# DeltaNet and ConvFFN block on eight cores: first scale by rows, late modulation sums over three stages, q's norm and part of the second inversions inside the chain

### What is the reference?

```
def reference(x, c, ctx, c_ctx, ...):
    h, hc = x, ctx
    for i in range(2):
        sh1, sc1, gt1, sh2, sc2, gt2 = split(silu(c) @ ada_w[i] + ada_b[i], 6)
        hin = rms_norm(h, norm_mix_w[i]) * (1 + sc1) + sh1
        if i == 0:
            csh1, csc1, ... = split(silu(c_ctx) @ ada_w[0] + ada_b[0], 6)
            hcin = rms_norm(hc, norm_mix_w[0]) * (1 + csc1) + csh1
            y = deltanet_mixer(hin, hcin, ...)
        else:
            y = pool_mixer(hin, pool_w_grp, pool_scale)
        h = h + gt1 * y
        h = h + gt2 * conv_ffn(rms_norm(h, norm_ffn_w[i]) * (1 + sc2) + sh2, ...)
    return h

def deltanet_mixer(...):
    # p = h @ w_in; q, k, v = silu(dw_conv(p[..., :3*1024])); q, k = l2norm(q), l2norm(k)
    # S_t = exp(g_t) (I - beta_t k_t k_t^T) S_{t-1} + beta_t k_t v_t^T;  o_t = S_t^T q_t / sqrt(dk), both directions
    # y = (rms_norm(o_f + o_b) * silu(z)) @ w_out

def conv_ffn(h, w_gate, w_up, conv_w, conv_b, w_down):
    return (silu(dw_conv(h @ w_gate, conv_w) + conv_b) * (h @ w_up)) @ w_down
```

### What was edited?

The first stage's scale is computed as rows: the conditioning vectors (two columns) are the stationary operand and 256 weight columns move, 32 products; ScalarE copies the rows, and 8 small products turn them into columns. The first two of the four loads of that matrix go ahead of the first weight units, and the second half of the scale is turned inside the first projection. The gates' weight is kept at 32 columns. The 80 late reductions are split as 40 in the projections (units 3 to 10), 16 in the chain and 24 in the ConvFFN of layer 0, where 24 tiles of 512 KB are loaded among the weights. The gates' cumulative sums move from the last piece of unit 2 to the middle of unit 3. The window's products use six PSUM banks in place of two. q's squares, sums, logarithm and exponential go into units 0 to 3 of the chain. Of the 33 steps of the second set of inversions, 14 stay before the meeting and 19 go into the first units. The second store and the fourth load of inversion blocks move from before the chain to unit 3, and GpSimd's clearing for unit 0 ahead of the meeting.

```diff
-LATE0 = KT + 44
+LATE0, LATE1 = 40, 56
...
+        gwh, gwl = sb("gates_hi", KT * G0, gw_at, F32R), sb("gates_lo", KT * G0, gw_at + 4 * KT * G0, F32R)
...
+        stage = lambda n: (astg if n < LATE0 else astc if n < LATE1 else astf)[n % NSTG]
...
-            if (v, i) == (2, 2):
+            if (v, i) == (3, 1):
...
-        def proj_first_pe(pe):
+        def proj_first_pe(pe, columns):
             pe.wait_ge(w_lo, 2)
             for k in range(KT):
+                if k == 1:
+                    columns(2)
+                    columns(3)
                 pe.wait_ge(n_lo, k + 1)
                 for v in range(2):
                     for i, (o, w) in enumerate(PIECES):
-                        for n, (wt, lo) in enumerate(((wh, 0), (wh, 1), (wl, 0))):
+                        for n, (wt, lo) in enumerate(((gwh, 0), (gwh, 1), (gwl, 0)) if v == 0 else ((wh[1], 0), (wh[1], 1), (wl[1], 0))):
                             x = (pxlv if lo else pxhv)[:, k, o:o + w]
-                            mm = pe.matmul(bank(3 * v + i, w), wt[v][:, k * P:(k + 1) * P], x, start=k == 0 and n == 0, stop=k == KT - 1 and n == 2)
+                            m = P if v else G0
+                            mm = pe.matmul(ps[0:m, (3 * v + i) * HALF:(3 * v + i) * HALF + w], wt[:, k * m:(k + 1) * m], x, start=k == 0 and n == 0, stop=k == KT - 1 and n == 2)
...
+        NWB = 6
...
-            need(pe, wq_pad, t - 1)
+            need(pe, wq_pad, t - NWB + 1)
             n, off = (WINW, 0) if i < HEADS else (WN, HALO)
             for k in range(KT):
-                mm = pe.matmul(bank(t % 2, n), wqb[t % NQB][:, k * P:(k + 1) * P], hinv[:, k, off:off + n], start=k == 0, stop=k == KT - 1)
+                mm = pe.matmul(bank(t % NWB, n), wqb[t % NQB][:, k * P:(k + 1) * P], hinv[:, k, off:off + n], start=k == 0, stop=k == KT - 1)
             mm.then_inc(wq_made, 1)
-            if t == NWU - 1:
-                pe.wait_ge(wq_sq, 1)
-                for j, (o, w) in enumerate(RP):
-                    mm = pe.matmul(bank(2 + j, w), ones, qsq[:, o:o + w], start=True, stop=True)
-                mm.then_inc(wq_sum, 1)
...
+        def q_squared(act):
+            act.wait_ge(wq_silu, 1)
+            act.activation(qsq[:, 0:HEADS * WN], q_all, ACT.Square).then_inc(wq_sq, 1)
+
+        def q_summed(pe, j):
+            pe.wait_ge(wq_sq, 1)
+            o, w = RP[j]
+            pe.matmul(bank(6, w), ones, qsq[:, o:o + w], start=True, stop=True).then_inc(wq_sum, 1)
+
+        def q_logged(act, j):
+            act.wait_ge(wq_sum, j + 1)
+            o, w = RP[j]
+            want(act, LNEXP)
+            act.activation(qsq[:, o:o + w], bank(6, w), ACT.Ln, bias=sc(C_EPS)).then_inc(ln_read, 1)
+
+        def q_root(act):
+            act.wait_ge(ln_read, 6)
+            want(act, LNEXP)
+            act.activation(qsq[:, 0:HEADS * WN], qsq[:, 0:HEADS * WN], ACT.Exp, scale=-0.5).then_inc(wq_rs, 1)
...
+        Q_UNITS = (1, 2, 3)
...
-            pool.wait_ge(c_loaded[r], loaded(n))
             if u not in REST_U:
+                pool.wait_ge(c_loaded[r], loaded(n))
...
+            if n in Q_UNITS:
+                q_summed(pe, Q_UNITS.index(n))
+                keys_turned()
+                pe.wait_ge(ln_read, 3 + Q_UNITS.index(n) + 1)
...
+        LATE_LAG = NGU + 1
...
+                if L == 0 and j > 1:
+                    late_dve(dve, LATE1 + j - 2)
             hidden(FT - 1)
             for m in range(KT):
+                if L == 0 and LATE1 + FT - 2 + m < NLATE:
+                    late_dve(dve, LATE1 + FT - 2 + m)
...
-        late_slot = lambda v: range(0, KT) if v == 0 else range(KT + 5 * (v - 2), min(KT + 5 * (v - 1), LATE0)) if 2 <= v < 11 else range(0)
-        LATE_N = [1, 1, 2, 2, 0, 1, 1, 2, 3, 4, 4, 3, 1, 1, 2]
-        INV_AT = [(2, 8), (4, 6), (4, 6), (2, 1), (1, 6), (4, 4), (4, 4), (4, 4), (2, 0)] + [(0, 0)] * 6
+        LATE_V = [0, 0, 0] + [5] * 8 + [0] * 7
+        late_slot = lambda v: range(sum(LATE_V[:v]), sum(LATE_V[:v + 1]))
+        assert sum(LATE_V) == LATE0
+        LATE_N = [0, 0, 0, 2, 1, 1, 1, 1, 2, 2, 3, 2, 0, 1, 0]
+        INV_AT = [(4, 4), (4, 4), (4, 3), (4, 5), (5, 5), (5, 5), (4, 5), (4, 4), (4, 4), (4, 4)] + [(0, 0)] * 5
         INV_SLOT = {(14, 1): (0, 3), (14, 2): (3, 8), (15, 0): (8, 12), (15, 1): (12, 16), (15, 2): (16, 21), (16, 0): (21, 25), (16, 1): (25, 29), (16, 2): (29, BLK + 1)}
-        INV_WIN = (BLK + 1, 2 * (BLK + 1))
-        INV_N = [2 * (BLK + 1) + sum(map(sum, INV_AT[:n])) for n in range(16)]
+        INV_WIN = [BLK + 1 + x for x in (0, 4, 6, 8, 10, 14)]
+        INV_N = [INV_WIN[-1] + sum(map(sum, INV_AT[:n])) for n in range(16)]
         assert INV_N[15] == 4 * (BLK + 1)
         late_n = lambda n: LATE0 + sum(LATE_N[:n])
-        assert late_n(len(CHAIN)) == NLATE
+        assert late_n(len(CHAIN)) == LATE1
...
-            load_unit(sp, 0)
-            load_unit(sp, 1)
             for i in range(KT // 2):
+                if i == 2:
+                    load_unit(sp, 0)
+                    load_unit(sp, 1)
                 sp.dma_start(adac[i][:, :].rearrange("p (h k c) -> p h k c", h=2, k=4),
-                             ada_c[:, :, :, 2 * P * i:2 * P * (i + 1)].rearrange("h k p c -> p h k c")).then_inc(adac_loaded[i // 2], 16)
+                             ada_c[:, :, :, 2 * P * i:2 * P * (i + 1)].rearrange("h k p c -> p h k c")).then_inc(adac_loaded[i], 16)
...
-            inv_store(sp, 1)
-            blk_load(sp, 3)
             sp.wait_ge(phase_end, 4 * 1)
             for n in range(len(CHAIN)):
+                if n == 3:
+                    inv_store(sp, 1)
+                    blk_load(sp, 3)
                 if n in (6, 10):
                     inv_store(sp, n // 4 + 1)
                 if 2 <= n + 1 < len(CHAIN):
                     chain_load(sp, n + 1)
-                for b in range(LATE0 if n == 0 else late_n(n - 1) + NSTG, min(late_n(n) + NSTG, NLATE)):
+                for b in range(LATE0 if n == 0 else late_n(n - 1) + NSTG, min(late_n(n) + NSTG, LATE1)):
...
+            for n in range(LATE1, LATE1 + NSTG):
+                late_load(sp, n)
             for i in range(NGU, P_GU[0] + FT):
                 pair_load(sp, i)
+                if i - LATE_LAG >= NSTG:
+                    late_load(sp, LATE1 + i - LATE_LAG)
+            for n in range(LATE1 + P_GU[0] + FT - LATE_LAG, NLATE):
...
-            meet(pool, 1)
+            all_stored(pool, 2 * HEADS)
+            pool.wait_ge(s_["kk_made"], 2 * NU)
             for t in (SA, SB):
                 pool.memset(t[:, :], 0.0).then_inc(zeroed, 1)
             pool.wait_ge(zeroed, 6)
-            for n in range(len(CHAIN)):
+            chain_pool(pool, 0)
+            meet(pool, 1)
+            for n in range(1, len(CHAIN)):
...
+            cut_hi(act, 0)
+            row_copy(0)
+            cut_hi(act, 1)
+            row_copy(1)
...
-            for k in range(3):
-                scaled(k)
+            scaled(0)
             scales(0)
+            scaled(1)
+            for u in range(2):
+                cut_lo(dve, u)
...
-            inv_run(dve, ichain, INV_WIN[0], INV_WIN[0] + 12)
+            inv_run(dve, ichain, INV_WIN[0], INV_WIN[1])
             for i in range(0, HEADS, 2):
                 win_dve(dve, i, wchain)
-                inv_run(dve, ichain, INV_WIN[0] + 12 + 5 * (i // 2), INV_WIN[0] + 17 + 5 * (i // 2))
-            inv_run(dve, ichain, INV_WIN[0] + 32, INV_WIN[1])
-            q_scaled(dve)
+                inv_run(dve, ichain, INV_WIN[i // 2 + 1], INV_WIN[i // 2 + 2])
             meet(dve, 1)
 
             def spare(n, place):
 
+                if (n, place) == (Q_UNITS[-1] + 1, 1):
+                    q_scaled(dve)
...
+            late_added(LATE1, NLATE, ((2, 1, 4, C_NFFN),))
...
-            for m in range(KT):
-                pe.wait_ge(adac_loaded[m // 4], 32)
+
+            def rows(i):
+                pe.wait_ge(adac_loaded[i], 16)
                 for k in range(KT):
-                    o = k * 2 * P + (m % 2) * P
-                    mm = pe.matmul(ps[:, (6 + m // 4) * HALF + 2 * (m % 4):(6 + m // 4) * HALF + 2 * (m % 4) + 2], adac[m // 2][:, o:o + P], sc(C_SILU + 2 * k, 2),
-                                   start=k == 0, stop=k == KT - 1)
-                if m % 4 == 3:
+                    mm = pe.matmul(ps[0:2, ROW_AT[i]:ROW_AT[i] + 2 * P], sc(C_SILU + 2 * k, 2), adac[i][:, 2 * P * k:2 * P * (k + 1)], start=k == 0, stop=k == KT - 1)
+                mm.then_inc(ada_rows, 1)
+
+            def columns(i):
+                pe.wait_ge(ada_copied, i + 1)
+                for m in (2 * i, 2 * i + 1):
+                    o = 7 * HALF + 2 * m
+                    mm = pe.matmul(ps[:, o:o + 2], mrow[:, m * P:(m + 1) * P], ident[0:2, 0:2], start=True, stop=True)
+                if i % 2:
                     mm.then_inc(ada_made, 1)
-            proj_first_pe(pe)
+
+            rows(0)
+            rows(1)
+            columns(0)
+            columns(1)
```

(74 more changed lines are left out.)

60 lines of the change are left out of this document (27 added, 33 removed).

### What did one profiled run look like?

The page is one execution under the profiler, slowest core; times in us unless marked ns, Lnnn a source line. Parts: engine busy times, 40 slices in busy tenths (PEclk is TensorE's granted clock), DMA queues, the critical chain, the costliest instruction groups (busy, mean ns, idle before and its releaser), DMA issues.

```text
span 1086.8 us, 15952 instructions; the slowest of 8 cores (1072.5 to 1086.8 us)
## 1 busy us (share of the span) xinstructions
PE 928.1 (85%) x6238; PEld 869.7 (80%) x6238; DVE 665.3 (61%) x1188; ACT 442.6 (41%) x840; POOL 77.6 (7%) x85
## 2 busy tenths in 40 slices
PE   1799689999978787874698999699779999779998
PEld 0399578888868676864698999699679999779998
DVE  3947899989845698893688997555232320443310
ACT  2435337687535554214365677442211120121100
POOL 0300111211200000101001000000000000000000
PEclk9959889999988988988799999899899999889999
DMA  9922747876597778886867768872898828838833
GB/s 266 324 58 57 234 116 224 248 244 197 169 238 222 212 191 250 260 286 134 211 148 217 219 173 247 246 242 79 251 339 313 265 75 288 331 120 305 274 106 129
DMA packets 147122, 231.15 MB, mean 213 GB/s; under 512 B 51631, under 2 KB 103975, under 8 KB 144999
## 3 DMA queue, kind: packets, MB, share of 16 engines
q1 hardware_dynamic: 144743, 221.74, 66.8%
q10 hardware_dynamic: 2304, 8.39, 2.6%
HBM read 204.70 MB, written 25.39 MB: 212 GB/s over the span
## 4 chain that ended last, share of the span: by engine, by line
PE 54%; DMA 16%; DVE 14%; SPq 10%; issue 4%; ACT 2%; DVEq 0%; ACTq 0%; PEldq 0%
PE ps L508 14%; PE ps L1155 8%; PE ps L1142 8%; PE ps L1146 8%; SPq L728 3%; DMA wgu<-w_units_in 3%; PE ps L1621 2%; DMA adac<-ada_c_in 2%; PE ps L944 2%; DMA invt_scratch<-invt 2%; PE ps L518 2%; PE ps L771 2%; SPq L832 2%; DMA k<-k_scratch 2%; DMA invt_scratch<-invtb 1%
## 5 line engine op out<-in xcount | busy, mean ns | idle before, releaser
L508 PE MATMUL ps<-pxh,wh 128*128 128x446 f32 (+1 forms) x360 | 141.6, 393 | 3.5 <-POOL wl L379 3.5
L508 PE MATMUL ps<-pxl,wh 128*128 128x446 f32 (+1 forms) x360 | 134.0, 372 | 0.0
L508 PE MATMUL ps<-pxh,wl 128*128 128x446 f32 (+1 forms) x360 | 133.6, 371 | 0.0
L596 DVE SCALAR_TENSOR_TENSOR acc<-pad,small,acc 128x1332 f32<-128x1332 f32 x64 | 120.9, 1889 | 2.2 <-ACT acc L561 0.5
L1142 PE MATMUL ps<-wide,wgu 128*128 128x148 f32 (+1 forms) x704 | 94.6, 289 | 11.8 <-DVE wide L1126 9.9
L1142 PEld LDWEIGHTS ps<-wide,wgu 128*128 128x128 f32 x704 | 90.1, 197 | 12.5 <-DVE wide L1126 10.4
L1146 PE MATMUL ps<-wide,wgu 128*128 128x148 f32 (+1 forms) x704 | 90.9, 282 | 0.0
L1146 PEld LDWEIGHTS ps<-wide,wgu 128*128 128x128 f32 x704 | 87.0, 191 | 0.0
L1155 PE MATMUL ps<-hid,wdn 128*128 128x148 f32 (+1 forms) x704 | 84.1, 282 | 1.0 <-issue 1.0
L1155 PEld LDWEIGHTS ps<-hid,wdn 128*128 128x128 f32 x704 | 83.7, 191 | 1.4 <-issue 1.4
L1185 DVE TENSOR_SCALAR facc<-fpad,small 128x148 f32<-128x148 f32 (+1 forms) x44 | 12.8, 292 | 116.3 <-ACT fpad L1165 116.3
(11 more groups left out here) (248 smaller groups left out, 1752.1 us busy)
## 6 DMA issues: line engine op xcount, KB each, us to landing
wgu<-w_units_in SPq DMA_DIRECT2D x49, 1024.0 KB, 6.1
astg<-ada_t_in SPq DMA_DIRECT2D x52, 512.0 KB, 6.6
wdn<-w_down_in SPq DMA_DIRECT2D x16, 1408.0 KB, 11.5
k<-k_scratch SPq DMA_DIRECT2D x30, 512.0 KB, 6.7
astc<-ada_t_in SPq DMA_DIRECT2D x28, 512.0 KB, 8.4
wraw<-w_units_in SPq DMA_DIRECT2D x17, 512.0 KB, 8.7
wqb<-w_units_in ACTq DMA_DIRECT2D x16, 512.0 KB, 12.0
decay<-gc_scratch SPq DMA_DIRECT2D x15, 512.0 KB, 8.0
```

Of the source, the lines that this page charges most:

```text
L508: mm = pe.matmul(out, wt[v % 2][:, k * P:(k + 1) * P], x, start=k == 0 and n == 0, stop=k == KT - 1 and n == 2)
L596: ins = dve.scalar_tensor_tensor(a[:, :], p_[:, j:j + CV], conv_tap(kv, h, j), a[:, :], ALU.mult, ALU.add)
```

### What were the times without the change?

| what | value |
|---|---|
| time, median of 3 runs | 1087.38 us (1085.16 to 1092.1) |
| the profiled execution | 1089.06 us, span of its slowest core 1086.8 us |
| spans of the cores | 1072.5 to 1086.8 us |
| busy over the span | PE 928.1 (85%), DVE 665.3 (61%), ACT 442.6 (41%), POOL 77.6 (7%) |
| DMA | 231.15 MB, mean 213 GB/s; the fastest fortieths of the span 339 and 331 GB/s |
| norm sums before the scale (PE, 128x446) | 43 records in the trace, 18.7 us |
| first stage's scale (PE, 128x2) | 128 records, 27.0 us |
| late reductions (DVE, 128x1024) in the projections | 52, 1,259 ns each |

### What happened to the run time?

The kernel now needs 1.2% less time.

The changed kernel took 1075.63 us (median of 4 runs, 1072.6 to 1077.94), the kernel before 1088.87 us (median of 4, 1085.16 to 1092.1). The ratio is 0.9878, with a 95% interval of 0.9835 to 0.9921: 13 us faster, where 34 us were forecast with a range of 1035 to 1073 us.

The account below looks back on a forecast made before the run. The prediction took TensorE to bound the kernel nearly everywhere, with gains at its waits. Start -27 us, chain -18 us and ConvFFN +11 us gave -34 us: 1053 us, 8 times in 10 between 1035 and 1073 us.

Parts of the forecast that it names:

- The start: Up to the projections: scale by rows, earlier loads, no waits for gates or third unit's low part; -27 us.
- The 3.5 us for the third weight unit: In the start: TensorE's wait for the third unit's low part was to go, saving 3.5 us.
- The entry: Into the chain: loads, q's norm and 19 inversion steps moved off the path to the meeting; unit 0 about 18 us earlier.
- The chain behind it: Later chain units: another 6 us won on UI waits, about 6 us given back for steps, q sums and their waits.
- The ConvFFN: Layer 0's ConvFFN: 24 added tiles, about 6 us for the first four, 0.3 to 0.5 us per later pair; +11 us.
- The forecast's slower case: ConvFFN loads at only 250 GB/s (some +45 us), early chain units VectorE-bound, only start's 20 us kept: about 1105 us.

Follow-up runs that it names:

- the first try: The changed kernel with all 33 steps of the second set ahead of the meeting again and the later sets' 66 steps spread as before: 1063.76 us, ratio 0.9770.

### Why was the prediction wrong: the chain behind its first unit grew by 18 us, where no growth was forecast?

The forecast was 34 us faster; 13 us were measured (1088.87 to 1075.63 us). The main cause is that steps of block inversions were moved into the chain's units, where TensorE waits for VectorE and for the loads behind a finished set. Cut into stretches (means of the cores), three of the forecast's four terms came out in size.

- **The start, forecast -27 us: right in size.** The projections of k and v ended 25.8 us earlier (430.7 to 404.9 us). The 64 records of the scale by rows took 7.07 and 8.65 us in two halves, 15.7 us against an estimate of 16. The clock helped: from 60 to 90 us its granted share was 0.94, where the kernel before, most of that stretch in its two-column products, had 0.56. The wait of 10.0 us for the gates' sums went as forecast. The 3.5 us for the third weight unit were not saved: that unit still came late, now by an 8.02 us load behind four reductions' tiles, and TensorE stood 4.3 us for the gates' rows, whose copies wait behind that unit's on ScalarE.
- **The entry, forecast "unit 0 about 18 us earlier": right in size, but not for all of its reasons.** It shortened by 19.7 us. In the kernel before, TensorE stood 12.36 us in unit 0 for a reduction's tile whose load lay behind 28 block loads (the forecast said 32) and a store; that wait is gone. But the 19 steps of inversions taken off the way to the meeting, at which all engines wait for one another ahead of the chain, brought only about 1 us of it: with all 33 steps there and the third set started a unit later, the entry was 68.1 us against 67.0. Taking q's norm off that way brought 4.6 us, of which the chain paid back 3.7.
- **The chain behind it, forecast as 6 us won on waits for UI (the addition on VectorE whose result TensorE multiplies next) and 6 us given back for the moved work, so 0 in sum: this is the step that failed.** The stretch from unit 0 to unit 14 grew by 18.4 us (233.6 to 252.0 us). Neither half held: behind unit 0 the waits for UI went from 10.7 to 11.9 us, and the moved work cost far more than 6 us. The cause is the 19 steps of the second set of inversions that went into the units, with the third and fourth sets later behind them. With the 33 steps all ahead of the meeting again, and the later steps spread as in the kernel before, that stretch fell to 229.5 us and the whole kernel to 1063.76 us, a ratio of 0.9770 [0.9717, 0.9823] against 0.9878 [0.9835, 0.9921] with the steps moved.
- **The ConvFFN, forecast +11 us: right, in part by luck.** It came out at +11.0 us, and without the 24 tiles it went back to the 320.1 us of the kernel before. The first pair behind the tiles cost about 6 us, as forecast. But a pair with its tile is 1.57 MB, at 330 GB/s 4.8 us and not the 4.6 us of the forecast; so reckoned, each of the 16 later pairs with a tile would have cost 0.7 us and the whole about 17 us. Instead TensorE did not wait at all from 804 to 852 us, with DMA at 330 GB/s, and some 5 us were lost elsewhere in that stage.

The forecast's slower case does not add up either: 45 us lost and 20 us kept give about 1112 us, not 1105; it did not come.

The 19 steps were priced as a share of VectorE's time; what they cost came on three roads. First, the end of a set is far dearer than a step: five operations over 1,024 columns, and the next set's start behind it, about 9 us in one piece, and it stood in unit 2 ahead of the addition that TensorE waits for. That unit came 23.0 us after the one before it, where it had been 16.3 us. The third set's end stood in unit 5 in the same way, ahead of a sum of states; the next unit came 21.1 us later, where it was 15.9 us before and with the 33 steps put back. Second, a wait costs more than its length: after 5.07 us of idleness the next 16 products took 3.75 us instead of 2.01, at a granted clock of 0.74 of full speed in that stretch, so partly at the lower of the two levels, 1.2 instead of 2.4 GHz. The Trainium skill, TensorE: Matmul & The Clock Gate, Part 1, states that the array drops to 4 of 8 pulses, 1.2 GHz, when it has been idle; this trace agrees. Third, a set's end also releases its store and, behind it in the queue, the loads of a later unit. The fourth set ended in unit 9; its store took 6.44 us, and TensorE then stood 8.58 us for unit 11's loads (5.0 to 10.2 us on the eight cores; 0.7 to 6.4 us with the 33 steps put back, where that set ends a unit earlier). With the second set's end put behind the addition in unit 2, the same number of steps per unit, unit 2 won 6 us and the next two lost 3.4 and 6.1 us (means of four cores): on those cores TensorE then waited 5.5 to 9.0 us for unit 4's loads. So a better place for one end does not pay by itself.

The moves around it are not the cause. With the 16 block loads issued behind unit 4's own loads the stretch stayed at 251.7 us; with q's norm put back ahead of the meeting it fell by 3.7 us while the entry grew by 4.6 us, and the time stayed (ratio 0.9878).

The steps had also left idle time behind. At the entry the chain's first loads were what everyone waited for, and VectorE stood idle for 17.2 us in one piece. So taking steps off the way to the meeting bought next to nothing. With all 33 there and the third set started in unit 1, the entry was 68.1 us against 67.0 us and the chain stretch 232.2 us (means of four cores): together 18.7 us below the changed kernel, about what the forecast had counted on. The time of that kernel as a whole is not known. In the first try the third set started in unit 0, and waited 8.90 us for its blocks; that is where a 12.1 us longer entry came from, and my expectation of 0 to 5 us missed it.

Of the 22.5 us between the changed kernel and the one with the 33 steps put back, 6.5 us lie at unit 2, 5.1 us between units 5 and 6 and 4.1 us at unit 11, at the ends of the second, third and fourth set; the rest comes in smaller pieces. The two kernels also spread the 66 steps of the third and fourth set differently, and no run changes one without the other. So how much is owed to the 19 steps alone and how much to that spread stays open.

### What carries over to other kernels?

Before moving work off a way that leads to a meeting, ask what ends that way: here it was loads, and the engine that was relieved only stood idle, while the same work in the loop behind was paid in full. Price a block of work by its largest piece in front of a wait, not by its mean; ask also which loads its end releases, and add what TensorE loses on its clock after each pause. Where a stream of weights already runs at 228 GB/s, count what stands ahead of the first late weight: 24 tiles cost 11 us, of which 6 us came at the first pair behind them.

### What was not expected of the hardware?

In each of the four runs of the changed kernel one core of every pair (0 and 1, 2 and 3, 4 and 5, 6 and 7) was slower than the other, by 8 to 19 us, and which one it was changed from run to run; the mean gap was 15.4 us, and 10.2 us in eleven runs of the kernel before. In the profiled run the spans were 1068.5 and 1053.9, 1068.7 and 1059.0, 1053.5 and 1070.8, 1068.4 and 1060.2 us, 12.5 us apart on average; in the profiled run of the kernel before, 8.1 us (1073.8 and 1082.5, 1076.1 and 1079.9, 1083.5 and 1072.5, 1078.0 and 1086.8). The time counts the slowest core, so such a gap hides part of a gain. The Trainium skill, HBM Reference, Specifications (TRN2), states that the two cores of a domain share its bandwidth, with about 358 GB/s each when both stream. The rates here are near that in places (317 GB/s over 100 us), but no run shows that sharing causes the gap.
